# A conditioning bias spread over four column tiles, and three other orders of work, in a one-layer S5, attention and expert block

## The edit

Four things are changed together. The product that adds b_ada becomes four products of 128 columns, one for each column group. The first adas run in pairs (two fills, then two sums), and h is turned in two halves, between which u's first two column tiles begin on the first half of h; the turns of the B and C matrices move behind that. VectorE rotates the states of tile h between the maximum and the normalisation of head h's softmax. Two of the four fills of the attention output go ahead of the last outputs of the scan. Banks and buffers are renamed to match.

```diff
-ADA_BANK = [4, 5, 4, 5, 2, 3, 0, 1, 2, 3, 0, 1]
+ADA_BANK = [4, 5, 6, 3, 6, 7, 0, 1, 2, 3, 0, 1]
...
-        z_re = [ssm_flat[:, 0:512], ao_flat[:, 0:512]]
-        z_im = [ssm_flat[:, 512:1024], ao_flat[:, 512:1024]]
+        z_re = [ao_flat[:, 0:512], ssm_flat[:, 0:512]]
+        z_im = [ao_flat[:, 512:1024], ssm_flat[:, 512:1024]]
...
-                pe.matmul(o[0:32, :], ident[:, r:r + 32], b_rows, start=False, stop=True,
-                          tile_position=(0, 0), skip_group_check=True).then_inc(ada_part, 1)
+                for q in range(4):
+                    v = slice(P * q, P * q + P)
+                    mm = pe.matmul(o[32 * q:32 * q + 32, v], ident[:, r:r + 32], b_rows[:, v], start=False, stop=True,
+                                   tile_position=(0, 32 * q), skip_group_check=True)
+                mm.then_inc(ada_part, 1)
...
-            for n in range(2):
-                ada_parts(n)
-                ada_sum(n)
-            pe.wait_ge(bc_padded, 1)
...
+            ada_parts(0)
+            ada_parts(1)
+            ada_sum(0)
+            ada_sum(1)
+            pe.wait_ge(bline_ready, 1)
+            ada_parts(2)
+            ada_parts(3)
+            ada_sum(2)
+            ada_sum(3)
+
+            pe.wait_ge(normed, 1)
+            turn_h(0)
+            turn_h(1)
+            wu = slot(arrive("u"), 8)
+            out_u = free_bank(0)
+            for half in range(2):
+                if half:
+                    pe.wait_ge(normed, 2)
+                    for g in (2, 3):
+                        pe.wait_ge(hT_ready, g - 1)
+                        turn_h(g)
+                for k in range(4 * half, 4 * half + 4):
+                    pe.wait_ge(hT_ready, k // 2 + 1)
+                    for m in range(2):
+                        mm = pe.matmul(out_u[:, m * T:(m + 1) * T], wu[:, k, m * P:(m + 1) * P], hT[:, k, :],
+                                       start=k == 0 and m == 0, stop=k == 7, skip_group_check=True)
+            mm.then_inc(fill_done, 1)
+            turn_bc()
...
             ada_parts(8)
+            pe.wait_ge(ada_emptied, 6)
             scores(0)
...
             values(HEADS - 1)
-            states_to_outputs(7)
             ada_sum(10)
             pe.wait_ge(att_ready, 4)
             arrive("ao")
             for b in range(4):
                 features("ao", b, 4, attT)
+                if b == 1:
+                    states_to_outputs(7)
             ada_parts(11)
...
             for b in range(4):
-                if b == 1:
+                if b == 3:
                     act.wait_ge(gelu_in, 1)
                     act.activation(gt_, gt_, ACT.Tanh, scale=GELU_C).then_inc(gelu_th, 1)
                 empty("ao", b, two(aoT, b))
...
             for h in range(HEADS):
                 head(h)
+                rotate(h)
+                normalise(h)
                 scan(h)
```

More of the change, by code:

```diff
@@ L262, in build @@
         pt_m = [attn_flat[:, 1536 + 384 * n:1920 + 384 * n] for n in range(2)]
-        turn_tmp = ao_flat[:, 1024:1536]
+        turn_tmp = ao_flat[:, 1536:2048]
         btct = carve(2048)
@@ L752, in tokens, with turn_bc, turn_h @@
                 mm.then_inc(fill_done, 1)
-            for n in range(2):
-                ada_parts(n)
-                ada_sum(n)
-            pe.wait_ge(bc_padded, 1)
[L759 to L782, removed]
+            def turn_bc():
+                pe.wait_ge(bc_padded, 1)
+                for r in range(2):
+                    for j in range(4):
+                        mm = pe.transpose(bank[r][:, j * P:(j + 1) * P],
+                                          b_bar[:, r, 4 * j:4 * j + 4, :].rearrange("p s c -> p (s c)"), ident)
+                mm.then_inc(bc_turned, 1)
+                pe.wait_ge(bc_padded, 2)
+                pe.wait_ge(vcol_ready, 1)
+                for r in range(2):
+                    for j in range(4):
+                        mm = pe.transpose(bank[2 + r][:, j * P:(j + 1) * P], c_pad[:, r, j, :], ident)
+                mm.then_inc(bc_turned, 1)
+            def turn_h(g):
                 for kk in range(2):
@@ L788, in _ @@
                 mm.then_inc(h_turned, 1)
-            pe.wait_ge(hT_ready, 4)
+            ada_parts(0)
[25 more added lines that the diff above has]
+            turn_bc()
             def inputs_to_states(n):
@@ L829, in _ @@
                         tokens(name, b, hT)
-                    else:
+                    elif name != "u" or b:
                         features(name, b, 8, hT)
@@ L1276, in _ @@
                 act.wait_ge(squares, n + 1)
[L1278 to L1286, removed]
+            for n in range(4):
+                copy_ada(n)
             for g in range(4):
@@ L1303, in _ @@
                     empty(name, b, vv[:, b, :] if name == "v" else two({"u": uT, "q": qT, "k": kT}[name], b))
+                    if name == "u" and b == 0:
+                        for m, dst in enumerate((BT, CT)):
+                            act.wait_ge(bc_turned, m + 1)
+                            for r in range(2):
+                                last = act.activation(dst[:, r, :, :].rearrange("p j s -> p (j s)"), bank[2 * m + r], ACT.Copy)
+                            last.then_inc(bc_ready, 1)
                     if b == 0:
@@ L1563, in shift @@
                 v = slice(512 * half, 512 * half + 512)
-                V.do(tt(xs[:, 0, v], xs[:, 0, v], bank[4 + half], ALU.add))
-                tt(xs[:, 1, v], xs[:, 1, v], bank[4 + half], ALU.add).then_inc(normed, 1)
+                shifts = bank[ADA_BANK[2 + half]]
+                V.do(tt(xs[:, 0, v], xs[:, 0, v], shifts, ALU.add))
+                tt(xs[:, 1, v], xs[:, 1, v], shifts, ALU.add).then_inc(normed, 1)
             shift(0)
@@ L1591, in _, with rotate @@
             tp3 = by_tile(tp)
-            def scan(n):
+            def rotate(n):
                 tc = tab_c[:, 2 * n:2 * n + 2, :]
@@ L1609, in scan @@
                 chain(tt(zi3, zi3, tp3, ALU.subtract))
+            def scan(n):
+                zr, zi = z_re[n % 2], z_im[n % 2]
                 if n >= 3 and n % 2:
@@ L1641, in head, with normalise @@
                 ts(mx, m1[:, 0:2], -1.0, None, ALU.mult).then_inc(max_ready, 1)
+            def normalise(h):
+                lo = lg_m[h % 2]
                 dve.wait_ge(exp_done, 2 * h + 2)
```

## What the kernel has to compute

```python
cond = jax.nn.silu(c)
mod = cond @ w_ada[l] + b_ada[l]
sh1, sc1, gt1, sh2, sc2, gt2 = split(mod, 6)
h = rms_norm(x, g_pre_mix[l]) * (1.0 + sc1) + sh1
q, k, v, u, g_att, g_ssm = split(h @ w_in)
# state space: x_t = Lbar x_{t-1} + Bbar u_t ;  y = Re(C x_t) + D u_t
att = softmax(q k^T / 8 + bias, causal) v @ w_att_out            # 8 heads of 64, one block of 256
y = gelu(s5_ssm(u, ...))
glu_v, glu_g = split(y @ w_glu)
ssm = (glu_v * sigmoid(glu_g)) @ w_ssm_out
y = (sigmoid(g_att) * att + sigmoid(g_ssm) * ssm) @ w_out
x = x + gt1 * rms_norm(y, g_post_mix[l])
h = rms_norm(x, g_pre_ffn[l]) * (1.0 + sc2) + sh2
x = x + gt2 * rms_norm(moe_ffn(h, ...), g_post_ffn[l])
```

## The kernel as it stood

| what | before |
|---|---|
| median of three runs | 1301.0 us (1300.46 to 1302.45) |
| the profiled execution's own time | 1302.41 us |
| its span in the profile | 1300.6 us |
| TensorE matmul busy | 1160.4 us (89%) |
| TensorE weight load busy | 577.6 us (44%) |
| VectorE busy | 293.6 us (23%) |
| ScalarE busy | 149.7 us (12%) |
| GpSimd busy | 134.4 us (10%) |
| mean granted TensorE clock | 0.964 |
| moved by DMA | 467.07 MB, mean 359 GB/s |

### One profiled run, no edit

How to read it: one execution, slowest core, us unless ns; L and a number is a source line. 1 busy time by engine, 2 the same in 40 slices (tenths; PEclk the granted TensorE clock), 3 DMA queues, 4 the chain that set the end, 5 groups by cost and what they waited for, 6 DMA issues and landing times.

```text
span 1300.6 us, 16745 instructions
## 1 busy us (share of the span) xinstructions
PE 1160.4 (89%) x6903; PEld 577.6 (44%) x6903; DVE 293.6 (23%) x595; ACT 149.7 (12%) x316; POOL 134.4 (10%) x199
## 2 busy tenths in 40 slices
PE   3999998987899999979999899999799998889874
PEld 0574765754445334334444244443344443345331
DVE  3372896223311111101111101111111111001102
ACT  2201111102011011001010001001010010001001
POOL 4441677011100000000000000000000000000000
PEclk9999999998799999989999989999899999899988
DMA  9987535094579999999999999999999999999995
GB/s 318 355 292 273 198 98 188 24 372 189 221 277 421 421 422 420 421 421 421 404 421 421 421 421 405 422 421 421 421 421 410 421 421 420 421 413 421 421 421 245
DMA packets 88882, 467.07 MB, mean 359 GB/s; under 512 B 12451, under 2 KB 13560, under 8 KB 39652
## 3 DMA queue, kind: packets, MB, share of 16 engines
q1 hardware_dynamic: 81632, 459.70, 87.0%
q0 software_dynamic: 1760, 5.11, 1.2%
q10 hardware_dynamic: 5412, 1.16, 0.4%
HBM read 464.88 MB, written 3.16 MB: 360 GB/s over the span
## 4 chain that ended last, share of the span: by engine, by line
PE 38%; SPq 37%; DMA 12%; DVE 7%; issue 4%; ACT 2%; POOL 1%; DVEq 0%; ACTq 0%
SPq L542 36%; DMA ring_w<-in_w_exp_out 10%; PE psum L737 7%; PE psum L1114 4%; PE psum L1007 4%; PE psum L1011 4%; PE psum L1016 3%; PE psum L750 3%; PE psum L719 2%; PE psum L1043 1%; DMA ring<-in_w_ada 1%; PE psum L1146 1%; PE psum L949 1%; DVE work L1616 1%; PE psum L726 1%
## 5 line engine op out<-in xcount | busy, mean ns | idle before, releaser
L1011 PE MATMUL psum<-ring_w,xe 128*64 128x512 f32 x960 | 213.2, 596 | 8.4 <-DMA ring_w<-in_w_exp_in 8.4
L1801 DVE TENSOR_SCALAR row_a<-psum 128x512 f32<-128x512 f32 (+1 forms) x37 | 22.1, 597 | 644.0 <-PE psum L1030 457.4
L1016 PE MATMUL psum<-ring_w,xe 128*32 128x256 f32 x1536 | 108.8, 429 | 38.6 <-DMA ring_w<-in_w_exp_in 37.3
L1011 PEld LDWEIGHTS psum<-ring_w,xe 128*64 128x64 f32 x960 | 65.5, 137 | 147.9 <-issue 119.1
L1116 PE MATMUL psum<-ring_w,aT 128*64 128x512 f32 x480 | 116.0, 605 | 7.3 <-DMA ring_w<-in_w_exp_out 6.7
L1007 PE MATMUL psum<-ring_w,xe 128*128 128x512 f32 x256 | 114.8, 599 | 4.7 <-DMA ring_w<-in_w_exp_in 4.7
L594 POOL TENSOR_SCALAR small<-small 128x1 f32<-128x1 f32 x8 | 1.5, 190 | 988.6 <-ACT row_g L1453 963.1
L737 PE MATMUL psum<-hT,ring 128*128 128x256 f32 x448 | 102.1, 383 | 0.7 <-ACT hT L1290 0.7
L737 PEld LDWEIGHTS psum<-hT,ring 128*128 128x128 f32 x448 | 83.5, 190 | 18.8 <-issue 7.3
L1016 PEld LDWEIGHTS psum<-ring_w,xe 128*32 128x32 f32 x1536 | 48.4, 119 | 96.2 <-DMA ring_w<-in_w_exp_in 60.9
L1389 ACT ACTIVATE row_b<-row_a 128x512 f32<-128x512 f32 (+1 forms) x37 | 20.5, 554 | 561.4 <-DVE row_a L1801 561.4
(11 more groups left out here) (299 smaller groups left out, 989.9 us busy)
## 6 DMA issues: line engine op xcount, KB each, us to landing
ring_w<-in_w_exp_in SPq DMA_DIRECT2D x256, 1024.0 KB, 26.3
ring_w<-in_w_exp_out SPq DMA_DIRECT2D x128, 1024.0 KB, 26.5
ring<-in_w_ada SPq DMA_DIRECT2D x12, 2048.0 KB, 16.5
ring<-in_w_in SPq DMA_DIRECT2D x8, 2048.0 KB, 15.2
ring<-in_w_out SPq DMA_DIRECT2D x2, 2048.0 KB, 12.3
ring<-in_w_glu SPq DMA_DIRECT2D x1, 2048.0 KB, 9.7
ring<-in_w_att_out SPq DMA_DIRECT2D x1, 2048.0 KB, 8.0
ring<-in_w_ssm_out SPq DMA_DIRECT2D x1, 2048.0 KB, 9.3
```

The source lines that it names most:

```text
L1011: mm = pe.matmul(bank[b][64 * n:64 * n + 64, :], rows[:, k, :], w[:, FF * b + 512 * n:FF * b + 512 * n + 512], start=k == 0, stop=False, t ...
L1016: mm = pe.matmul(bank[0][32 * n:32 * n + 32, 256 * b:256 * b + 256], rows[:, k, :], w[:, FF * b + 256 * n:FF * b + 256 * n + 256], start=k ...
```

## On the chip

Faster: a run takes 0.67% less time than it did.

The kernel with the change takes 1292.6 us (median of five runs, 1291.0 to 1294.4) against 1301.0 us before (five runs, 1300.2 to 1302.5): a ratio of 0.9933 with a 95% interval of 0.9922 to 0.9945, or 8.4 us less. The profiled execution took 1293.19 us, its span is 1291.3 us, the mean granted clock 0.957.

A forecast was written before the change was run, and what follows sets the result against it. The expert weights' DMA stream, restarting only after the router, was taken to bound the end, so TensorE's earlier savings count fully. Terms of 1.5, 2.5, 1.7 and 7 us sum to 12.7 us; predicted 1288.5 us, range 1283 to 1294.

The forecast's parts named there:

- the four terms: Ahead of the router: 1.5 us at the start, 2.5 for b_ada products, 1.7 in the head loop, 7 in the tail; sum 12.7.
- the start: First modulations up to u: u gains about 3 us, the moved turns of B and C take back 1.7; 1.5 us net.
- the b_ada products between u and the heads: Six products where TensorE never idles, each 0.5 to 0.6 us over four column tiles instead of 1.02: 2.5 us.
- the head loop: Rotating states under the softmax removes TensorE's 0.77 us wait on the skip and a like one: 1.7 us.
- the tail: Half the attention output, 7 us, covers the 5.09 us wait for states; with two cheaper b_ada products, 23 instead of 30 us.
- The rival that the probabilities would come too late for TensorE: Head loop: the 5 us rotation delays probabilities, TensorE waits over 2 us in each of eight heads, 1304 us; slower had 0.04.
- u's own weights set the start: At the start: paired fills and half-wise h allow u near 38.5, but its weights, the fifth 2.1 MB load, land near 43.5.
- a saving ahead of the router passes to the end one for one: Expert weights stream only after the router, so what TensorE saves in the first 340 us should move the end equally.
- One reading behind the forecast: Expert weight stream: DMA engines stay full to the end, tenths of 9 from slice 10 on, mostly 421 GB/s.

## Afterwards

### Why the prediction was right in its direction and too large in its size

Forecast were 1288.5 us within 1283 to 1294 us; measured are 1292.6 us, so the gain is 8.4 us where 12.5 us were expected. By the two profiles the four terms came to a loss of 2.6 us at the start (forecast: a gain of 1.5), 3.7 us for the b_ada products between u and the heads (2.5), 2.1 us in the head loop (1.7) and 4.3 us in the tail (7), together 7.5 us where glu begins. So the products and the heads came out larger than forecast, the tail smaller, and the start with the wrong sign.

In what follows a modulation is one of the twelve half rows, made by a "fill" (the product of c with 2 MB of weights), b_ada's product and a sum. The start is the time from the first fill to the fill behind u's first two column tiles; the tail is the time from the eleventh modulation, behind the heads, to glu, the gated product behind gelu.

**The main cause of the gain is the b_ada product over four column tiles.** It alone took the kernel to 1296.3 us, 5.0 us less (ratio 0.9955, 0.9942 to 0.9968). A 512-column product in one column group added 0.85 us to TensorE's chain; four products of 128 columns in four groups add 0.22 us, as they run side by side. The Trainium skill, page "TensorE: Matmul & The Clock Gate", section "Part 3: Packing small matmuls — row/col tiling", says that matmuls addressed to different tiles of the array run concurrently; the trace agrees, with 0.22 against 0.85 us. The prediction had the mechanism and mis-sized the term: it estimated that the four would still take 0.5 to 0.6 us, so 2.5 us for the six products between u and the head loop; they gave 3.72 us. The four products of the start gave nothing in that kernel's profile, where the start took 32.53 us as before: a wait of 1.39 us for the fourth modulation's weights and a slow fill behind it (3.44 us) took up what they had saved.

**The head loop came out as forecast.** VectorE's rotation under the softmax was to remove two waits of TensorE on the skip (VectorE's product that adds D u), 1.7 us. From the head loop's first product to the eleventh modulation the time went from 90.09 to 88.01 us, 2.08 us; with the b_ada products alone changed it stayed at 90.15 us. The rival that the probabilities would come too late for TensorE did not occur: no wait is left in the loop.

**The start was forecast to gain 1.5 us, and that step is wrong: with the old order of the start put back the changed kernel took 1289.2 us (ratio 0.9902, 0.9888 to 0.9917), 3.4 us less than with the new one.** The forecast let u's own weights set the start, at 43.5 us. They landed when it said (issued at 25.37 us and 18.0 us under way, so at 43.4 us), but u began only at 46.14 us: it is the fourth modulation's load that sets the start. The wait for it ends at 37.21 us, and both of the last sums, VectorE's shift and the first turns of h come behind it. Three costs show.

- The forecast left out that the turns of h's second half now stand inside u. From u's first product to what follows it was 7.10 us before (46.68 to 53.78) and is 8.37 us after (46.14 to 54.51), 1.3 us more.
- The turns of B and C, 1.8 us, which the forecast did count, had stood between the fills, where a wait would now have covered them, and were moved to a place where TensorE has no gap. With them in the wait for the fourth modulation's weights the kernel took 1288.5 us (ratio 0.9904, 0.9885 to 0.9924, which touches the 0.9922 to 0.9945 of the change) and the start 31.13 instead of 35.10 us.
- The wait of 3.16 us can take TensorE's clock down: the fill behind it took 3.64 us instead of 1.92, the stretch up to the last sum 6.1 instead of 4.1 us at a granted clock of 0.52, that is mostly the lower of its two levels, 1.2 GHz. Another execution with the same work for TensorE up to there, the one with the attention output's weights loaded earlier, kept 1.00, 2.4 GHz, over an equal wait, and its start took 32.46 us.

In that execution u began at 43.61 us, where the forecast had it, and yet the fill behind it came at 53.82 us, as late as before (53.78): at the full clock the first two costs take back the 3.1 us that u gains. So even then the new start gains nothing over the old, which took 32.53 us before and 31.92 us with the cheaper b_ada products.

On the clock, the Trainium skill, page "TensorE: Matmul & The Clock Gate", section "HAM oscillation — how this bites in real kernels", tells of waits for DMA behind which the matmuls start at the lower clock; the trace agrees, with 0.52 behind the wait of 3.16 us. The Trainium skill, the same page, "Part 1: The HAM clock gate", tells of the same kernel showing, at its start, a different number of slow matmuls from run to run; here the change from run to run shows behind a later wait, with 1.00 in the other execution.

**The tail was forecast to gain 7 us, 23 us from the eleventh modulation to glu instead of 30; it took 25.77 us.** The mechanism is right: half of the attention output covers the last scan, and no wait for states is left. The step that failed left a term out: the attention output's own weights. Their load is issued at 211.72 us, when the last gate's fill has left its slot, and lands at 219.8 us. Before, that was hidden in the wait for the states; now TensorE waits 2.85 us for it. In this execution the half behind the wait then ran slowly, 8.83 instead of 7.1 us. In two other executions with the same tail, those of the kernels with the old start and with the turns of B and C in the wait, waits of 2.73 and 2.67 us were followed by 7.14 us, and the tail took 23.97 and 23.92 us. With the attention output's weights loaded ahead of glu's, and nothing else in TensorE's, VectorE's, ScalarE's or GpSimd's work changed, it took 21.00 us and the kernel 1286.6 us (ratio 0.9898, 0.9881 to 0.9916). So the forecast of 23 us is near the 23.9 us partly by luck: the new order by itself is worth 2 us more than forecast, and the wait that was left out takes some 2.7 us of it back.

With the old order of the tail put back it took 27.09 us and the kernel 1294.6 us (ratio 0.9946, 0.9931 to 0.9960, which overlaps with 0.9922 to 0.9945): the times alone do not show a gain of the new order, and the profiles put it at 1.3 us, or at 3.1 to 3.2 us where the clock stays up behind the wait. The other 2.93 us, from 30.02 to 27.09, are the twelfth modulation's b_ada product (0.6 us), an earlier start of the last scan (GpSimd takes it up 0.2 us ahead of the eleventh modulation's fill, where before it was 0.9 us behind) and a higher clock in the attention output, 13.98 instead of 15.02 us.

**That a saving ahead of the router passes to the end one for one held.** Glu is 7.48 us earlier, the first load behind the router 7.14 us, and the span 9.3 us; the difference is mostly the first expert's first products, at a lower clock in the profile before (3.10 against 1.94 us), which other executions show in either kind. One reading behind the forecast was off: before, the tenths of 9 in the page's row of DMA begin at 390 us (the thirteenth of its 40 slices) and not at slice 10, so the DMA is not full for some 50 us behind the router; the saving passed through that stretch all the same.

What stays open: the intervals are 3 to 5 us wide, and the parts that the experiments give (5.0 us for the products, 2.1 for the heads, 1.3 for the tail, some 3.4 lost at the start) come to 5.0 us and not to 8.4; the profile behind the 1.3 us had lost some 1.8 us to the clock in the tail, and the earlier start of the last scan is in none of these parts. The first fill, ahead of which nothing in TensorE's work was changed, began between 20.02 and 21.36 us in the seven profiles, so over 1 us of any single time is chance. How often the clock falls was seen in few profiles: in two of the three with this start. The change without the b_ada products was not run, and neither were the two repairs, early attention weights and the turns in the wait, together.

### What to carry to other kernels

When work is pulled ahead of a wait, ask what else arrives in that wait: the weights of the work pulled ahead may be in flight just as long, and a change of the order of loads, with no engine's work touched, can be worth more than the new order itself (here 4.8 us, from 25.77 to 21.00, against 1.3 to 3.2 us). When TensorE's chain is shortened at a kernel's start, count the landing of every load on it, the last one needed first, and leave movable work (here the turns of B and C) in the gaps. A small product that added a bias into one column group of a tiled result cost 0.85 us here; cut over the four groups it cost 0.22 us, a quarter.

### What was not expected of the hardware

The same program of TensorE, behind equal waits of 3.16 and 3.19 us for weights, ran on at a granted clock of 0.52 in one execution and of 1.00 in another, 2.0 us apart in a stretch of some 4 us of work. A wait of 1.39 us in the kernel with the b_ada products alone was also followed by a slow fill (3.44 us), and one of 1.70 us in the kernel with the turns of B and C in the wait was not (1.92 us). In the tail it is the same: behind a wait of 2.85 us for the attention output's weights the next half took 8.83 us, behind waits of 2.73 and 2.67 us it took 7.14. Nor does the granted clock tell all: the very first fill took 3.64 us before and after, where later ones take 1.92, in a stretch (21.25 to 24.60) that the profile puts at 1.00; why stays open. And issuing can itself be held up: the chain of waits after (start, length, what) shows the fourth load's issue taking 7.27 us, before the 20.05 us to its landing.

```profile
9.81 7.27 SPq L536
...
17.12 20.05 DMA ring<-in_w_ada
```
